# Second attention's first weights, rotation tables and norm vectors fetched in the first mixture of experts, and the weight split moved ahead of the input norm

### What is the reference?

```python
x = x + _mla(_rms(x, g_attn_a), ...)                 # layer 0
x = x + _ec_moe(_rms(x, g_ffn[0]), w_router, ...)    # 16 experts
x = x + _gqa_axial(_rms(x, g_attn_b), w_qkv, g_qn, g_kn, w_o, row, col)   # layer 1
x = x + _ec_moe(_rms(x, g_ffn[1]), ...)
y = _rms(x, g_final)

def _gqa_axial(h, w_qkv, g_qn, g_kn, w_o, row, col):
    proj = h @ w_qkv                                 # 16 query heads, 8 key and 8 value heads of 128
    q = _axial_rope(_rms(q, g_qn), row, col)
    k = _axial_rope(_rms(k, g_kn), row, col)
    return _block_attention(q, k, v, HD ** -0.5) @ w_o
```

### What does the change do?

The first weights of head group 0 (both halves, six transfers), the rotation table and the two head norm vectors are issued by SP at the end of the first mixture's block, into slots 4 to 7, each when the split of what lay there is done. The norm vector of x follows when slot 3 is free. The attention block no longer issues them. ACT and DVE split these weights ahead of x's first tile instead of after its turned copy. POOL's order changes from table, root of tile 2 + h to root of tile 2 + h, table.

```diff
@@ attention block, SP
             for t in range(2):
                 sp.dma_start(norm.x[:, t % 2, :], norm.x_tile_of(t)).then_inc(norm.x_landed[t], 16)
-            sp.dma_start(norm.gain, norm.gain_row).then_inc(norm.gain_landed, 16)
-            weights(0, 0, 0)
-            weights(0, 0, 1)
-            sp.dma_start(rope, io.rope_b).then_inc(tables_landed, 16)
-            sp.dma_start(gains[:, 0, :], row_broadcast(io.g_qn_b[0])).then_inc(tables_landed, 16)
-            sp.dma_start(gains[:, 1, :], row_broadcast(io.g_kn_b[0])).then_inc(tables_landed, 16)
@@ attention block, POOL
             pool.wait_ge(tables_landed, 48)
-            for h in range(3):
-                table(h)
-                norm.pool_tile(pool, 2 + h, half[:, 0:1])
+            norm.pool_tile(pool, 2, half[:, 0:1])
+            table(0)
+            norm.pool_tile(pool, 3, half[:, 0:1])
+            table(1)
+            norm.pool_tile(pool, 4, half[:, 0:1])
+            table(2)
             norm.pool_tile(pool, TILES - 1, half[:, 0:1])
@@ attention block, ACT
+            split_high(0, 0, 0)
+            split_high(0, 0, 1)
             norm.act_tile(act, 0)
             norm.act_tile(act, 1)
             for i in range(TILES + 2):
                 if i < TILES:
                     norm.act_copy(act, i)
-                if i == 0:
-                    split_high(0, 0, 0)
-                    split_high(0, 0, 1)
@@ attention block, DVE
+            split_low(0, 0, 0)
+            split_low(0, 0, 1)
             norm.dve_tile(dve, 0)
             for i in range(TILES + 2):
                 if i + 1 < TILES:
                     norm.dve_tile(dve, i + 1)
                 if i < TILES:
                     norm.dve_copy(dve, i)
-                if i == 0:
-                    split_low(0, 0, 0)
-                    split_low(0, 0, 1)
@@ mixture block, SP, after the last expert's loads
+            if layer == 0:
+                for h in range(2):
+                    wait_low(sp, LAST - 1, 4 + h)
+                    shared.b_weights(sp, 0, 0, h)
+                wait_low(sp, LAST - 1, 7)
+                shared.b_tables(sp)
+                wait_low(sp, LAST, 3)
+                sp.dma_start(shared.b_norm_gain, row_broadcast(io.g_attn_b[0])).then_inc(shared.b_gain_landed, 16)
@@ shared
+    def b_weights(self, sp, g, slot, h):
+        half_k = KD // 2
+        w_raw = self.arena[:, 4 * SLOT:8 * SLOT].rearrange("p (b k n) -> p b k n", b=2, k=KD)
+        src = self.io.w_qkv_b[0].rearrange("(h k p) n -> h p k n", h=2, p=P)[h]
+        dst = w_raw[:, slot, h * half_k:(h + 1) * half_k, :]
+        landed = self.b_w_landed[h]
+        sp.dma_start(dst[:, :, 0:2 * HD], src[:, :, bass.ds(g * 2 * HD, 2 * HD)]).then_inc(landed, 16)
+        sp.dma_start(dst[:, :, 2 * HD:3 * HD], src[:, :, bass.ds(g * HD + HEADS * HD, HD)]).then_inc(landed, 16)
+        sp.dma_start(dst[:, :, 3 * HD:],
+                     src[:, :, bass.ds(g * HD + (HEADS + KV_HEADS) * HD, HD)]).then_inc(landed, 16)
+
+    def b_tables(self, sp):
+        sp.dma_start(self.b_rope, self.io.rope_b).then_inc(self.b_tables_landed, 16)
+        sp.dma_start(self.b_gains[:, 0, :], row_broadcast(self.io.g_qn_b[0])).then_inc(self.b_tables_landed, 16)
+        sp.dma_start(self.b_gains[:, 1, :], row_broadcast(self.io.g_kn_b[0])).then_inc(self.b_tables_landed, 16)
```

More of the change, by code:

```diff
@@ L106, with __init__ @@
 class InputNorm:
-    def __init__(self, s, x_tile_of, gain_row, xnT, psum, x, xn, junk, gain, xnT_lo=None):
+    def __init__(self, s, x_tile_of, gain_row, xnT, psum, x, xn, junk, gain, xnT_lo=None, gain_landed=None):
         self.x_tile_of, self.gain_row, self.xnT, self.ps = x_tile_of, gain_row, xnT, psum
@@ L116, in __init__ @@
         self.x_landed = [s.sem("norm_x_landed0"), s.sem("norm_x_landed1")]
-        self.gain_landed = s.sem("norm_gain_landed")
+        self.gain_landed = gain_landed or s.sem("norm_gain_landed")
         self.ssq_ready = s.sem("norm_ssq_ready")
@@ L804, in gqa_block @@
         w_hi = shared.over_raw(nc, "b_w_hi", [P, 2, KD, W], 8)
-        rope = arena[:, 6 * SLOT:6 * SLOT + TILES * 2 * HD].rearrange("p (t a n) -> p t a n", a=2, n=HD)
-        gains = arena[:, 7 * SLOT:7 * SLOT + 2 * HD].rearrange("p (g n) -> p g n", g=2)
+        rope, gains = shared.b_rope, shared.b_gains
         squares = arena[:, 0:3 * HD].rearrange("p (h n) -> p h n", h=3)
@@ L836, in gqa_block @@
                          junk=core.probsT[:, :, :, :].rearrange("p j k n -> p (j k n)"),
-                         gain=out_flat[:, 2 * D:3 * D], xnT_lo=xnT_lo)
+                         gain=shared.b_norm_gain, xnT_lo=xnT_lo, gain_landed=shared.b_gain_landed)
         first_turns = core.T[:, :, :, :].rearrange("p b k n -> p b (k n)")
-        w_landed = [s.sem("w_landed0"), s.sem("w_landed1")]
-        tables_landed, tables_ready = s.sem("tables_landed"), s.sem("tables_ready")
+        w_landed, tables_landed, tables_ready = shared.b_w_landed, shared.b_tables_landed, s.sem("tables_ready")
         half_ready, w_high, w_split = s.sem("half_ready"), s.sem("w_high"), s.sem("w_split")
@@ L858, in weights @@
                     sp.wait_ge(w_split, g * 2 - 1 + h)
[L859 to L865, removed]
+                shared.b_weights(sp, g, slot, h)
             for t in range(2):
                 sp.dma_start(norm.x[:, t % 2, :], norm.x_tile_of(t)).then_inc(norm.x_landed[t], 16)
-            sp.dma_start(norm.gain, norm.gain_row).then_inc(norm.gain_landed, 16)
-            weights(0, 0, 0)
-            weights(0, 0, 1)
-            sp.dma_start(rope, io.rope_b).then_inc(tables_landed, 16)
-            sp.dma_start(gains[:, 0, :], row_broadcast(io.g_qn_b[0])).then_inc(tables_landed, 16)
-            sp.dma_start(gains[:, 1, :], row_broadcast(io.g_kn_b[0])).then_inc(tables_landed, 16)
             for t in range(2, TILES):
@@ L1935, in __init__ @@
         self.landed = [s.sem(f"landed{j}") for j in range(SLOTS)]
-        arena = self.raw.rearrange("p s n -> p (s n)")
+        self.b_w_landed = [s.sem("b_w_landed0"), s.sem("b_w_landed1")]
+        self.b_tables_landed = s.sem("b_tables_landed")
+        self.b_gain_landed = s.sem("b_gain_landed")
+        self.arena = arena = self.raw.rearrange("p s n -> p (s n)")
+        self.b_rope = arena[:, 6 * SLOT:6 * SLOT + TILES * 2 * HD].rearrange("p (t a n) -> p t a n", a=2, n=HD)
+        self.b_gains = arena[:, 7 * SLOT:7 * SLOT + 2 * HD].rearrange("p (g n) -> p g n", g=2)
+        at = 15 * HD + 6 * SAMPLE + 2 * D
+        self.b_norm_gain = arena[:, at:at + D]
         self.w_o_a = arena[:, (SLOTS - 4) * SLOT:].rearrange("p (k n) -> p k n", n=D)
         self.w_o_b = arena[:, (SLOTS - 8) * SLOT:].rearrange("p (k n) -> p k n", n=D)
+    def b_weights(self, sp, g, slot, h):
[12 more added lines that the diff above has]
+        sp.dma_start(self.b_gains[:, 1, :], row_broadcast(self.io.g_kn_b[0])).then_inc(self.b_tables_landed, 16)
     def over_raw(self, nc, name, shape, first_slot):
```

### Where does the old version spend its time?

One profiled execution on the slowest core, in us unless ns is written; L12 is line 12 of the kernel. 1 busy time (PEld: TensorE's weight loads), 2 busy tenths in 40 slices (PEclk: granted clock), 3 DMA queues, 4 the chain that ended last, 5 costly groups with the idle time before them and its releaser, 6 DMA issues. The chain is left out here.

```text
span 2406.4 us, 32340 instructions
## 1 busy us (share of the span) xinstructions
PE 2205.8 (92%) x11028; PEld 1677.9 (70%) x11028; DVE 1613.7 (67%) x1832; ACT 1261.6 (52%) x1486; POOL 545.4 (23%) x430
## 2 busy tenths in 40 slices
PE   8899998969999999977899999969969999999993
PEld 5677776747777777746788888757756777777772
DVE  3566664578888888855566566552258888888883
ACT  3444443157777777743443434341107777777772
POOL 1100000012234233205232222200000332344222
PEclk9999998979999999987999999989979999999997
DMA  7000004769999999934111112152169999999983
GB/s 264 1 14 8 13 14 156 280 228 378 385 385 378 396 382 383 351 95 135 36 49 49 49 48 61 56 191 88 70 245 342 382 381 389 390 380 383 393 295 126
DMA packets 169530, 520.40 MB, mean 216 GB/s; under 512 B 11808, under 2 KB 49440, under 8 KB 169184
## 3 DMA queue, kind: packets, MB, share of 16 engines
q1 hardware_dynamic: 162272, 494.05, 54.4%
q0 software_dynamic: 7168, 25.17, 4.5%
HBM read 481.43 MB, written 37.75 MB: 216 GB/s over the span
## 5 line engine op out<-in xcount | busy, mean ns | idle before, releaser
L1764 DVE TENSOR_TENSOR m_w_lo<-s_raw,m_w_hi 128x2048 fp32r<-128x2048 f32 x384 | 865.9, 2288 | 144.6 <-ACT m_w_hi L1713 143.0
L1713 ACT ACTIVATE m_w_hi<-s_raw 128x2048 fp32r<-128x2048 f32 x384 | 731.1, 1916 | 175.9 <-PE m_ps_down L1809 77.3
L1807 PE MATMUL m_ps_gate<-m_w_hi,m_xeT_hi 128*96 128x512 f32 x512 | 206.0, 402 | 3.8 <-DVE m_xeT_lo L1770 3.8
L1807 PE MATMUL m_ps_down<-m_w_hi,m_hidT_hi 128*96 128x512 f32 x512 | 203.9, 398 | 3.8 <-DVE m_hidT_lo L1770 3.8
L1809 PE MATMUL m_ps_gate<-m_w_hi,m_xeT_lo 128*96 128x512 f32 x512 | 204.3, 399 | 0.0
L1809 PE MATMUL m_ps_down<-m_w_hi,m_hidT_lo 128*96 128x512 f32 x512 | 204.1, 399 | 0.0
L1807 PE MATMUL m_ps_up<-m_w_hi,m_xeT_hi 128*96 128x512 f32 x512 | 203.9, 398 | 0.0
L1684 POOL DMA_INDIRECT acc<-m_ye,m_row_scatter x32 | 47.0, 1469 | 688.4 <-ACT m_ye L1730 688.4
L1809 PE MATMUL m_ps_up<-m_w_hi,m_xeT_lo 128*96 128x512 f32 x512 | 202.7, 396 | 0.0
L1808 PE MATMUL m_ps_gate<-m_w_lo,m_xeT_hi 128*96 128x512 f32 x512 | 202.5, 395 | 0.0
L1808 PE MATMUL m_ps_down<-m_w_lo,m_hidT_hi 128*96 128x512 f32 x512 | 202.3, 395 | 0.0
(11 more groups left out here) (228 smaller groups left out, 4200.4 us busy)
## 6 DMA issues: line engine op xcount, KB each, us to landing
s_raw<-in_w_gate SPq DMA_DIRECT2D x128, 1024.0 KB, 7.6
s_raw<-in_w_up SPq DMA_DIRECT2D x128, 1024.0 KB, 7.3
s_raw<-in_w_down SPq DMA_DIRECT2D x128, 1024.0 KB, 7.8
s_raw<-in_w_qkv_b SPq DMA_DIRECT2D x16, 512.0 KB, 5.8
s_raw<-in_w_qkv_b SPq DMA_DIRECT2D x32, 256.0 KB, 6.1
s_raw<-in_w_o_b SPq DMA_DIRECT2D x1, 8192.0 KB, 23.2
acc<-o_x SPq DMA_DIRECT2D x12, 512.0 KB, 2.6
xn<-o_xn SPq DMA_DIRECT2D x12, 512.0 KB, 3.0
```

The lines of the kernel that those rows point to most:

```text
L1713: act.activation(hi[:, split, :, :].rearrange("p k n -> p (k n)"), raw[:, slot, :], ACT.Copy).then_inc(hi_ready, 1)
L1764: dve.tensor_tensor(lo[:, split, :, :].rearrange("p k n -> p (k n)"), raw[:, slot, :], hi[:, split, :, :].rearrange("p k n -> p (k n)"), A ...
L1807: pe.matmul(out[:, cols], left_hi[:, k, :], hi[:, split, kk, cols], start=(k == 0), stop=False)
```

### How fast was the old version?

| what | value |
|---|---|
| median of 3 executions | 2408.5 us (2407.91 to 2412.36) |
| span of the profiled execution | 2406.4 us |
| PE, DVE, ACT, POOL busy over the span | 92%, 67%, 52%, 23% |
| last transfer of expert weights in the first mixture, issued | until 1034.4 us |
| last scatter of the first mixture, issued | 1070.97 us |
| attention block starts (first load of x issued) | 1079.85 us |
| square of x tile 0 on ACT | 1083.13, 1.06 us |
| first two weight splits on ACT | 1091.36, 1.90 us and 1093.72, 1.91 us |
| projection of tile 0 on PE ends, ACT reads it | 1104.22 us |
| projection of tile 2 on PE | 1116.0 to 1121.6 us |
| projection of tile 5 on PE ends, ACT reads it | 1146.34 us |

### Did it help?

Change in run time: -0.22%.

Over 12 executions each, the kernel after takes 2402.33 us and the kernel before 2407.61 us (medians). The ratio is 0.9978 with a 95% interval of 0.9969 to 0.9987, so the gain is 5.3 us, between 3.1 and 7.5 (2407.6 times the distance from 1). So it is not settled whether the kernel is faster by more than 0.2%. One of the twelve executions before took 12498.38 us; without it that median is 2407.31 us. The profiled execution of after spans 2401.3 us against 2406.4.

What follows compares the result with a forecast made beforehand. A chain through all engines was taken to set the time in the second attention's head; PE 5.5 to 6.5 us ahead, part lost again, left 4.9 to 5.9, about 5.5 in sum: 2403.0 us, between 2400.0 and 2406.5.

Steps and rivals of the forecast that it cites:

- The mixture keeps its time: First mixture's block: the transfers move where DMA engines stand idle and the last expert's weights are already issued; no time lost.
- x's first scaling starts 0.5 us earlier: DVE, attention head: scaling waited for the norm vector until 1087.09; now it starts after DVE's subtractions, about 1086.5.
- The first product 1.5 us earlier, and perhaps 1 us of clock because the gap ahead of it goes: PE, first projection: the product follows tile 1's turning, about 1094.2 instead of 1095.73; PE without the gap leaves 0.50 sooner.
- Tile 2 no longer waits, and the second projection runs at full clock: PE: tile 2's x and root ready by about 1097, its turning waited until 1106.93; PE then 5.5 to 6.5 us ahead.
- Part is lost again, since tile 5's root and the third table hold tile 0's rotation and so tile 4's turning: POOL and PE: root near 1112.5 to 1113.3, tile 4's turning near 1120 (1125.34 before); 4.9 to 5.9 us gained remain.
- The sum of 5.5 us: Whole kernel: the head's gain, about 5.5 us, is kept by the serial rest, giving 2403.0 us.
- PE stays at the lower clock through the second and third projection: Strongest way to slower: PE at 0.50, 10.2 us each, costs 9.2 us and gives 2412; slower had chance 0.04.

### Why was the prediction right in sum, and where it was not?

The main cause of the measured gain is that the rotation tables and head norm vectors no longer land last, behind 2 MB of weights. All times here are counted from the attention block's first load of x. Before, the six weight transfers were issued ahead of the tables, POOL started its first table at 16.27 us, the root of token tile 2 stood behind it until 22.37, and PE was idle for 2.74 us and fell to the lower clock. The three rows of the kernel before:

```profile
1088.53 0.80 SPq L872 DMA_DIRECT2D s_raw<-in_rope_b  x1
...
1096.12 3.53 POOL L908 TENSOR_TENSOR b_tables<-s_raw 128x768 f32<-128x768 f32 x1 [9.47 <-DMA s_raw<-in_g_kn_b]
...
1102.22 0.55 POOL L146 TENSOR_TENSOR b_norm_rstd<-b_norm_ssq,b_minus_half 128x1 f32<-128x1 f32 x1
```

That made the second projection take 10.95 us, and 6.45 after the change: 4.5 of the 6.7 us that ACT's reading of the sixth projection gained (66.49 to 59.78). With the early fetch as the only change the first table starts at 7.41, that wait is gone, and the sixth projection is read at 59.55. With the weights issued in the attention block again it is read at 59.85, and with the tables issued there again at 59.62, so what counts for this part is that the tables do not stand behind the weights. The other 2.2 us stand ahead of the first projection. With the whole change they come from the splits done ahead of x and from an earlier rise of the clock. With the early fetch alone the same part is 2.4 us, and there it comes with x's norm vector, for which DVE had waited until 7.24; that vector was early in every kernel with the fetch and was never moved by itself, so its share is read from the traces and not shown by a run.

- "The mixture keeps its time": right. The last expert's stretch took 54.84 us before and 54.77 after, with 338 GB/s moved beside a PE that was busy 5.00 of 5.00 us.
- "x's first scaling starts 0.5 us earlier": wrong. It started 0.07 us later, counted from the block's start. DVE was free at 6.45 us, near the forecast, but POOL's small operation for the mean, 0.19 us before, took 1.56 us beside DVE's subtraction, and the root came behind it. The step had left that out. With the splits put back behind tile 0, and all else as in the change, tile 0's turning starts at 6.79 us instead of 8.65.
- "The first product 1.5 us earlier, and perhaps 1 us of clock because the gap ahead of it goes": near in size, but the reason for the clock is not borne out. The first product came 1.20 us earlier, and the first projection took 7.52 us instead of 8.49 to ACT's reading. The rows show the clock behind that: the last product at half speed starts 3.56 us after the first product (18.24 less 14.68) instead of 5.68 (21.56 less 15.88). But with the splits put back behind tile 0 and all else as in the change, PE has a gap of 0.93 us ahead of the first product, as the 0.92 before, and the same takes 3.55 us (17.64 less 14.09). So the gap did not decide it, the forecast 1 us was luck, and what brought the clock up sooner stays open.
- "Tile 2 no longer waits, and the second projection runs at full clock": right, and the largest term, 4.50 us (10.95 between two readings before, 6.45 after). The reason was half right. The table ahead of the root was a cause: swapping only these in the kernel before brought the second projection 4.38 us earlier. The transfer of tile 2's x behind the weights was not: in that same kernel ACT's square of tile 2 still waited 1.70 us for x (1.69 before), and PE had no gap.
- "Part is lost again, since tile 5's root and the third table hold tile 0's rotation and so tile 4's turning": the step that failed in size. I took PE to be 5.5 to 6.5 us ahead and 4.9 to 5.9 to remain. PE was 6.67 us ahead after the second projection and 6.67 at tile 4's turning. Tile 5's root waits for its square on ACT, which follows tile 3's turning on PE and so moved with PE (38.67 to 32.00). POOL stood idle for 3.68 us ahead of that root before and 1.60 after, so the third table did not hold it in either. Where the third table does come last, the loss is real: with POOL's new order as the only change, 1.3 of 4.4 us were lost again.
- The sum of 5.5 us: the head gained 6.7; the timed kernels differ by 5.3 us, with 3.1 to 7.5 in the interval, which holds both. That the timed figure fell near the forecast is partly chance, since four kernels that read the sixth projection within 0.3 us of this one measured ratios of 0.9965 to 0.9969, where this one has 0.9978.
- "PE stays at the lower clock through the second and third projection": did not happen. Both took 6.45 us.
- What the prediction did not see: two of the three parts add nothing. With the early fetch alone the sixth projection is read at 59.55. The splits ahead of x on top of it give 59.81, no difference that one execution each can resolve, and POOL's new order on top of it, with the splits behind tile 0, costs 2.07 us (61.62).

### What carries over to other kernels?

When a block starts with a burst of transfers, ask which small one lands last and which engine idles for it: here, with x's norm vector moved as well, moving either the large or the small one out of the queue bought nearly all of 6.7 us. On an engine that works in program order, put work whose data are there into the time in which it would wait, ahead of the wait: POOL's tables behind a root that hangs on ACT cost 2.07 us. And when a change has several parts, time each with the others undone: here the early fetch alone gave all of it, POOL's new order then cost 2.07 us, and the splits ahead of x only repaired that.

### What did the runs show of the hardware?

A small POOL operation that started during a DVE subtraction of two SBUF operands waited for its end. With the split ahead of x, POOL's TENSOR_SCALAR on 128x1 took 1.56 us and ended 0.06 us after DVE's pair of 2.29 us subtractions; the same operation took 0.19 or 0.20 us for the other five tiles. In the other direction, DVE's scaling of a tile took 1.28 us alone and 2.75 to 2.80 beside a table on POOL. The kernel before paid for this too: the first operation of its first table took 3.53 us beside DVE's subtraction, and 1.84 in the two later tables, so 1.7 us of what stood ahead of tile 2's root were this wait. The Trainium skill says this in "SBUF — State Buffer", section "SBUF: two separate sides": the port pair that DVE and GpSimd share is a lock held for a whole instruction, and the other engine blocks. The trace agrees, with the end of the 1.56 us operation at the end of the subtraction.

The head's first projection shows the clock from the products' own times. In the timeline of PE after the change, four lines, and then two windows with the granted clock (0.50 and 1.00) behind POOL's column:

```profile
1099.27 0.63 PE L1102 MATMUL b_ps_projected<-b_w_lo,b_xnT 128*128 128x512 f32 x1
1099.70 0.44 PE L1103 MATMUL b_ps_projected<-b_w_hi,b_xnT_lo 128*128 128x512 f32 x1
1099.97 0.40 PE L1101 MATMUL b_ps_projected<-b_w_hi,b_xnT 128*128 128x512 f32 x1
1100.21 0.39 PE L1102 MATMUL b_ps_projected<-b_w_lo,b_xnT 128*128 128x512 f32 x1
```

```profile
1096.20:1099.20 3.00, 3.00 (x9) 2.39 (x8) 3.00 (x2) 2.06 (x3) 3.00 (x4) 0.50 0.02 4
1100.20:1103.20 3.00, 3.00 (x14) 2.45 (x13) 0.00 (x0) 0.00 (x0) 2.83 (x5) 1.00 0.22 90
```

Starts are 0.43 us apart up to 1099.70, then 0.27, and about 0.23 from 1099.97 on: the granted clock goes from its lower level (1.2 GHz, 0.50) to the full one (2.4 GHz, 1.00) within one product. PE had been busy without a gap since it began to turn tile 1 at 1094.55.
